# Moving VectorE's weighed copies one round on, and spreading the adaLN pieces anew, in a two-layer trunk kernel

**Profiler page.** One profiled execution on the slowest core, in us unless ns is written; L12 is line 12 of the kernel. 1 busy time (PEld: TensorE's weight loads), 2 busy tenths in 40 slices (PEclk: granted clock), 3 DMA queues, 4 the chain that ended last, 5 costly groups with the idle time before them and its releaser, 6 DMA issues.

```text
span 1795.8 us, 23011 instructions
## 1 busy us (share of the span) xinstructions
PE 1617.2 (90%) x8892; PEld 1355.6 (75%) x8892; DVE 1060.6 (59%) x1839; ACT 756.8 (42%) x1051; POOL 658.4 (37%) x420
## 2 busy tenths in 40 slices
PE   6999999799999988999579999888999998899993
PEld 6888777588777767888468878666877775888882
DVE  4326367546556465898642544754555565489885
ACT  2433265343232343776352324543332325267761
POOL 0432331433423334444343233225234234434442
PEclk9999998899898999999889989889989999999997
DMA  8245354155553237999542323213323322879995
GB/s 294 95 129 188 99 186 141 62 170 182 164 176 118 71 117 258 343 381 380 200 150 95 106 74 118 94 39 118 118 94 103 108 71 71 304 273 381 382 372 187
DMA packets 184197, 314.71 MB, mean 175 GB/s; under 512 B 8464, under 2 KB 106896, under 8 KB 184080
## 3 DMA queue, kind: packets, MB, share of 16 engines
q1 hardware_dynamic: 166560, 255.91, 42.1%
q10 hardware_dynamic: 12368, 38.35, 5.5%
q0 software_dynamic: 5152, 18.88, 3.0%
HBM read 268.54 MB, written 44.56 MB: 174 GB/s over the span
## 4 chain that ended last, share of the span: by engine, by line
PE 59%; DVE 16%; POOL 8%; DMA 8%; ACT 5%; issue 5%; POOLq 0%; ACTq 0%; DVEq 0%; SPq 0%
PE pj L487 15%; PE pj L489 14%; PE pj L488 14%; POOL w_lo L1968 6%; PE ov L685 5%; DVE ada_part L1367 4%; ACT w_hi L992 2%; DMA aux<-in_e_up 2%; PE tr L677 2%; DMA gate<-in_e_down 2%; PE sc L669 1%; DVE aux L1596 1%; DVE work L1605 1%; PE tr L545 1%; DVE x_res L1844 1%
## 5 line engine op out<-in xcount | busy, mean ns | idle before, releaser
L1972 POOL TENSOR_TENSOR w_lo<-raw,w_hi 128x512 fp32r<-128x512 f32 (+2 forms) x304 | 401.8, 1354 | 780.3 <-ACT w_hi L992 780.2
L487 PE MATMUL pj<-w_hi,hT_hi 128*128 128x256 f32 (+3 forms) x1744 | 616.2, 353 | 22.6 <-POOL w_lo L1968 13.0
L489 PE MATMUL pj<-w_hi,hT_lo 128*128 128x256 f32 (+3 forms) x1744 | 595.6, 342 | 0.0
L488 PE MATMUL pj<-w_lo,hT_hi 128*128 128x256 f32 (+3 forms) x1744 | 595.3, 341 | 0.0
L487 PEld LDWEIGHTS pj<-w_hi,hT_hi 128*128 128x128 f32 x1744 | 336.2, 193 | 78.4 <-POOL w_lo L1968 20.2
L489 PEld LDWEIGHTS pj<-w_hi,hT_lo 128*128 128x128 f32 x1744 | 334.7, 192 | 36.5
L488 PEld LDWEIGHTS pj<-w_lo,hT_hi 128*128 128x128 f32 x1744 | 335.7, 192 | 31.9 <-issue 0.5
L992 ACT ACTIVATE w_hi<-raw 128x2048 fp32r<-128x2048 f32 (+2 forms) x94 | 178.2, 1896 | 204.7 <-PE pj L489 134.0
L1148 ACT ACTIVATE work<-work,mneg 128x128 f32<-128x128 f32 (+1 forms) x96 | 54.0, 562 | 203.3 <-DVE mneg L1588 203.2
L685 PEld LDWEIGHTS ov<-val,work 128*128 128x128 f32 x640 | 93.7, 207 | 55.7 <-DVE work L1605 43.4
L685 PE MATMUL ov<-val,work 128*128 128x64 f32 x640 | 100.0, 292 | 33.0 <-DVE work L1605 28.9
(11 more groups left out here) (350 smaller groups left out, 2567.5 us busy)
## 6 DMA issues: line engine op xcount, KB each, us to landing
raw<-in_w_in SPq DMA_DIRECT2D x48, 1024.0 KB, 6.2
raw<-in_w_ada SPq DMA_DIRECT2D x80, 512.0 KB, 3.8
y_rows<-val ACTq DMA_DIRECT2D x34, 512.0 KB, 6.9
x_rows<-mask SPq DMA_DIRECT2D x23, 512.0 KB, 8.0
raw<-in_e_up SPq DMA_DIRECT2D x11, 1024.0 KB, 15.1
gate<-in_e_up SPq DMA_DIRECT2D x11, 1024.0 KB, 14.4
gate<-in_e_gate SPq DMA_DIRECT2D x10, 1024.0 KB, 13.6
merged<-in_e_down SPq DMA_DIRECT2D x10, 1024.0 KB, 13.3
```

Of the source, the lines that this page charges most:

```text
L487: nc.tensor.matmul(dst, sta[0], mov[0], start=first, stop=False)
L488: nc.tensor.matmul(dst, sta[0], mov[1], start=False, stop=False)
L489: return nc.tensor.matmul(dst, sta[1], mov[0], start=False, stop=final)
L1972: ins = nc.gpsimd.tensor_tensor(wlo(p)[:, i:i + n], raws(p)[:, i:i + n], whi(p)[:, i:i + n].bitcast(F32), ALU.subtract)
```

**Starting point.**

| what | value |
| --- | --- |
| time, median of 3 (lowest to highest) | 1792.95 us (1785.96 to 1795.34) |
| profiled execution, its own time | 1797.54 us |
| its span | 1795.8 us |
| TensorE matmul busy | 1617.2 us, 90% |
| VectorE busy | 1060.6 us, 59% |
| ScalarE busy | 756.8 us, 42% |
| GpSimd busy | 658.4 us, 37% |
| mean granted TensorE clock | 0.948 |
| chain that ended last | PE 59%, DVE 16%, POOL 8%, DMA 8%, ACT 5%, issue 5% |

**Reference program.**

```python
for l in range(DEPTH):
    mod = (cond @ w_ada[l] + b_ada[l])[:, None, :]          # 1024 -> 6 * 1024
    sh_m, sc_m, g_m, sh_f, sc_f, g_f = jnp.split(mod, 6, axis=-1)
    h = rms_norm(x, norm_mix_g[l]) * (1.0 + sc_m) + sh_m
    x = x + g_m * token_mixers(h, ...)                       # A, B, C, D
    h = rms_norm(x, norm_ffn_g[l]) * (1.0 + sc_f) + sh_f
    x = x + g_f * moe_ffn(h, ...)

# one mixer: 128-query blocks, keys up to the block's end
s = jnp.einsum('bqhd,bkhd->bhqk', q[:, q0:end], k[:, :end])
w = weights_fn(s, ...)      # softmax in A, C, D; B: exp(log_sigmoid(z) + reversed cumsum)
o = jnp.einsum('bhqk,bkhd->bqhd', w, v[:, :end])
merged += sigmoid(h @ w_gate_b) * (o @ w_branch[b])
```

**Patch.** The copy of the weighed values of unit j goes from the end of VectorE's round j+2 to the head of round j+3, with one copy after the last round; the reciprocal stays in round j+2 without a wait behind it. The adaLN halves are dealt anew: of 48 in layer 0, A, B, C and D have 12, 8, 16 and 12 instead of 12 each, and of 32 in layer 1 8, 4, 12 and 8 instead of 8 each. In B they go to rounds 2, 3, 6, 7, 10, 11, 14 and 15. In the list of loads the third and the fourth gate load stand ahead of the halves of steps 6 and 10 instead of 8 and 12.

```diff
--- before.py
+++ after.py
@@ -164,8 +164,13 @@
 
     rest = [(l, n) for n in range(ADA_FIRST, ADA_CHUNKS)] + [(l + 1, n) for n in range(ADA_FIRST) if l + 1 < DEPTH]
     each = len(rest) // 4
-    steps = [2 + m * 15 // each for m in range(each)]
-    return [a for i, a in zip(steps, rest[b * each:(b + 1) * each]) if i0 <= i < i1]
+    first = (0, each, 2 * each - 4, 3 * each, 4 * each)
+    mine = rest[first[b]:first[b + 1]]
+    if b == B:
+        steps = [i for i in range(2, 16) if i % 4 >= 2][:len(mine)]
+    else:
+        steps = [2 + m * 15 // len(mine) for m in range(len(mine))]
+    return [a for i, a in zip(steps, mine) if i0 <= i < i1]
 
 
 def piece_list(stop):
@@ -187,7 +192,7 @@
                 out += proj(b + 1)
             for i in range(4):
                 out += [("gate", l, (b, i // 2, i % 2))]
-                out += [("ada_half", *a) for a in ada_during(l, b, (0, 4, 8, 12)[i], (4, 8, 12, 99)[i])]
+                out += [("ada_half", *a) for a in ada_during(l, b, (0, 4, 6, 10)[i], (4, 6, 10, 99)[i])]
             out += [("branch", l, b)]
         out += [("out", l, (n, k)) for n in range(2) for k in range(2)]
         if stop == ("mix", l):
@@ -1571,7 +1576,21 @@
                     step(nc.vector.tensor_copy(mask[:, 384:512], mask_tail(b)), ("mask", l, b))
                 for a in ada_during(l, b, 0, 1):
                     ada_sum(*a)
+                def weighed(j):
+
+                    h, t = UNITS[j]
+                    dst = o_sb[:, t, h * HD:(h + 1) * HD]
+                    dve.wait_ge(*af("ov_full", (l, b, j)))
+                    if b == B:
+                        nc.vector.tensor_copy(dst, bank["ov"][:, 0:HD]).then_inc(*ev("ov_free", (l, b, j)))
+                    else:
+                        dve.wait_ge(*af("dve_step", ("rinv", l, b, j)))
+                        nc.vector.tensor_scalar(dst, bank["ov"][:, 0:HD], rinv[:, j % 4:j % 4 + 1], None, ALU.mult).then_inc(
+                            *ev("ov_free", (l, b, j)))
+
                 for i in range(len(UNITS) + 2):
+                    if i >= 3:
+                        weighed(i - 3)
                     if i < len(UNITS):
                         h, t = UNITS[i]
                         w = (t + 1) * P
@@ -1607,19 +1626,12 @@
                         ada_later(*a)
                     if i == TURN_STEP:
                         outputs_low(l, b, "ov", 0)
+                    if i >= 2 and b != B:
+                        nc.vector.reciprocal(rinv[:, r:r + 1], rowsum[:, r:r + 1]).then_inc(*ev("dve_step", ("rinv", l, b, j)))
                     stats(l, b, i - 1)
-                    if i >= 2:
-                        dst = o_sb[:, t, h * HD:(h + 1) * HD]
-                        if b == B:
-                            dve.wait_ge(*af("ov_full", (l, b, j)))
-                            nc.vector.tensor_copy(dst, bank["ov"][:, 0:HD]).then_inc(*ev("ov_free", (l, b, j)))
-                        else:
-                            step(nc.vector.reciprocal(rinv[:, r:r + 1], rowsum[:, r:r + 1]), ("rinv", l, b, j))
-                            dve.wait_ge(*af("ov_full", (l, b, j)))
-                            nc.vector.tensor_scalar(dst, bank["ov"][:, 0:HD], rinv[:, r:r + 1], None, ALU.mult).then_inc(
-                                *ev("ov_free", (l, b, j)))
                     for a in ada_during(l, b, i + 1, i + 2):
                         ada_sum(*a)
+                weighed(len(UNITS) - 1)
 
             def outputs_low(l, b, name, c):
                 dve.wait_ge(*af("high_made", ("oT", *(l, b, c))))
```

**Forecast.** TensorE was taken to set the pace of the attention rounds, except where VectorE holds it up. Terms: 13 (B's idle time) + 5 (clock) + 8 (outside B) - 6 (C of layer 0) = 20 us less; 1773 us, range 1757 to 1791.

**After the run.** Change in run time: -0.34%.

The kernel takes 1788.3 us (median; 1782.7 to 1797.2) against 1794.7 us (1786.0 to 1798.5) before. The ratio is 0.9966, with an interval of 0.9957 to 0.9976. It is faster, but by a third of what was forecast.

A forecast was written before the change was run, and what follows sets the result against it.

The forecast's parts named there:

- the price of C in layer 0: Mixer C, layer 0: a third half ahead of the second gate load delays TensorE's low parts; wait put at 6 us.
- what could make the kernel slower: Attention rounds: VectorE waits for halves at round ends, C's wait lowers the clock for several rounds; 1804 us; slower 0.10.
- Half of B's idle time, 13 us: Mixer B: of about 27 us of TensorE idle time in two windows, half goes, 13 us less.
- the other term: Mixer B: some 5 us less from a better granted clock for TensorE.
- Four halves fewer in B: Mixer B: four adaLN halves per layer leave, 4 x 1.53 = 6 us of VectorE each.
- The copy outside B: Mixers outside B: of TensorE's 28.9 us wait for VectorE's copy of the weights, 8 us saved.

**Why the prediction was wrong.**

**The main cause.** The move of VectorE's copy of the weighed values to the head of its next round is worth some 20 to 24 us, and the rest of the change, above all the sixteen adaLN halves (512 KB loads of the modulation weights) that mixer C of layer 0 now has, takes most of it back. Moved alone, the copy brought the kernel from 1792.1 to 1767.7 us (a gain of 15 to 36 us by its interval); the new deal of halves and the new order of loads alone, with the copy in its old place, took it from 1792.5 to 1808.1 us; together they gave 1788.3. The two pieces nearly add up: 24 saved and 16 to 21 lost. The forecast's gains came to 26 us and its losses to 6; the gains were nearly there, the losses were about three times as large. With the old deal put back in layer 0 alone the kernel took 1778.1 us and its C 74.9 us, after 89.3 us in the changed kernel: half of what was lost is the deal in layer 0. How the other half parts into the order of loads and the deal in layer 1 is open, since the intervals of those runs overlap. That 1788.3 us still lies in the forecast's range of 1757 to 1791 is owed to the width of the range.

**The step that failed** is the price of C in layer 0, put at 6 us: C grew by 13 us over the kernel before and by 16 over the copy moved alone (89.3 us, after 76.3 and 73.2). The forecast saw the spot: two halves in one round put a third half ahead of C's second gate load in the list of loads, and that half waits for VectorE's first sum. It put the low part of the gate weight, which TensorE needs, at 415 to 418 us. The low part came at 415.2 us, and TensorE's wait for it was 4.8 us, as sized. What followed had no term in the sum, though the forecast named the lower clock and VectorE's waits for halves among what could make the kernel slower.

- TensorE's idle time in this mixer rose from 2.8 to 12.2 us. Beside the 4.8 it waited 3.3 us for exponentials, which stood behind ScalarE's waits for loads: 8.2 us for the gate load, and 10.1 us (4.6 before) for the branch load, which stands behind all sixteen halves. It waited 2.4 us (1.6 before) for the copied weights, and VectorE 8.4 us for halves that landed late.
- The other 3.7 us are longer busy time at a lower clock: 0.88 and 0.77 in the two stretches of 10 us around the first wait, after TensorE had stood idle for more than half of the first of them. The 0.64 of the last 9 us is no proof of a loss by itself, as the kernel before ended this mixer at 0.52 over 6 us.

With the gate load alone moved ahead of the third half, the 4.8 us wait was gone and C took 83.3 us. Of the 7 us still missing against before, 4.2 are idle time, 2.4 of them the wait for exponentials beside the late branch load (10.2 us for ScalarE there), and 2.8 are longer busy time. The branch load and the halves were not put right one by one, so what each costs beyond these waits is argued, not shown.

**Half of B's idle time, 13 us: wrong in its kind.** TensorE's idle time in the B mixers of the two layers fell only from 26.6 to 24.3 us (22.3 with the copy alone), and its wait for the copied weights there, which was to become seldom, rose from 18.4 to 20.6 us. What fell was its busy time, by 5.0 and 7.9 us, at a clock of 0.92 and 0.97 instead of 0.89 and 0.88; only about 1 us of each is work that left, the eight small matmuls that finish a piece. The total for B, 15 us in the profiled pair against 18 in the forecast, came out near, by the other term. Some of this is luck: the 27 us of idle time that the forecast halved were read in part from a window of layer 1 that holds 60 us of B and 40 us of what follows, and the profiled execution of the changed kernel had one of the highest clocks among its runs (0.954). Over the whole kernel the clock was no better: the runs of both kernels average 0.950.

**Four halves fewer in B: no gain in layer 0.** B of layer 0 took 93.3 and 96.4 us with eight halves at the new steps in two kernels, and 90.1 to 90.6 us with twelve at the old ones in three, the copy being moved in all. The new steps put a sum into VectorE's round 10, where the latent is scaled, and TensorE then waited 3.4 us for the copied weights; with the eight halves in other rounds that wait was gone and B took 90.4 us. In layer 1 four halves instead of eight gave some 2 to 6 us in B, and the kernel's time showed nothing of it (1778.1 us with the new deal in layer 1 alone, 1775.1 with the old deal in both layers).

**The copy outside B: right in sign.** The forecast had 8 us; the mixers other than B and C of layer 0 lost 9.7 us together in the profiled pair, 3.2 of idle and 6.5 of busy time. It did not come, as forecast, from TensorE's wait for the copied weights: outside B that stood at 10.5 us before and at 9.5 after, and in the whole kernel at 28.9 us before and at 26.2 with the copy alone.

**The earlier gate loads** had no term in the sum; that VectorE would wait for halves was named only as a way to a slower kernel. It did wait, 13.3 us in all. With the copy moved and the old deal it was 9.4 us in the new order of loads and nothing in the old one.

**What to carry to other kernels.**

When the same work is dealt out anew, follow each load in the queue that issues it: a load that must wait for a buffer holds back every load behind it, also those whose buffers are free, and the price is not the first wait alone but also the later loads and the clock. Time the parts of a compound change one at a time; here a copy moved by one round was worth 20 to 24 us, and the new deal of halves and order of loads cost most of it. And where an engine waits at the end of its turn for another's result, try taking that result at the head of its next turn: VectorE's waits for the weighed values fell from 168.0 to 98.2 us.

**What the runs showed of the hardware.**

**A shorter wait can pay twice.** With the copy moved alone, TensorE's idle time in the eight mixers fell from 46.5 to 36.7 us, and its busy time for the same matmuls from 642.9 to 621.6 us: the granted clock of C in layer 0, for one, was 1.00 where it had been 0.96 before and was 0.92 in the changed kernel. The size is of one pair of executions, whose clocks over the whole kernel were 0.948 and 0.955; the 14 runs of the kernel before beside this one average 0.9506 and its own four 0.9545, so the clock's share of the gain in the medians is likely smaller. The clock has two levels, and a stretch of mean 0.77 is one that was partly at the lower. The Trainium skill, "TensorE: Matmul & The Clock Gate", Part 1, names them as 1.2 and 2.4 GHz; the traces agree, with matmuls of 512 columns that follow each other by 0.43 us near 254 us of the kernel before and by 0.23 us near 248 us.

**VectorE's sums stretch beside GpSimd.** Two sums took 1.53 us by themselves, and 3.25 us while GpSimd was making low parts, in the timelines of the changed kernel, B of layer 1:

```profile
1112.65 6.04 POOL L1984 TENSOR_TENSOR w_lo<-raw,w_hi 128x512 fp32r<-128x512 f32 x4 [10.89 <-ACT w_hi L997]
...
1115.99 3.25 DVE L1372 SCALAR_TENSOR_TENSOR ada_part<-raw,cond,ada_part 128x512 f32<-128x512 f32 x2
```

Over the kernel these sums took 127.7 us before and 131.4 with the copy alone put back, and 141.4 to 146.8 us in the six kernels with the copy moved. So it goes with the copy's move; that it is GpSimd's work they meet there was seen at this place and not counted over the kernel. The Trainium skill, "SBUF — State Buffer", section "SBUF: two separate sides", says that a VectorE operation with two SBUF inputs and a GpSimd operation that reads SBUF lock each other out of a shared port pair; the longer sums here agree with that.
